# A hybrid RG-LRU and attention layer: own recurrent scans from zero in earlier steps, two operations per tile of y at the end

### What does this kernel compute?

```python
def linear_scan(a, u, h0):
    def combine(l, r):
        return l[0] * r[0], r[0] * l[1] + r[1]
    a_cum, b_cum = lax.associative_scan(combine, (a, u), axis=1)
    return a_cum * h0[:, None, :] + b_cum

def rglru_bidir(...):
    for d in range(2):
        a_c, u_c = rglru_coeffs(x_ctx, w_a[d], b_a[d], w_i[d], b_i[d], lam[d])
        a_l, u_l = rglru_coeffs(x_lat, w_a[d], b_a[d], w_i[d], b_i[d], lam[d])
        if d == 1:
            a_c, u_c, a_l, u_l = (jnp.flip(t, axis=1) for t in (a_c, u_c, a_l, u_l))
        h_c = linear_scan(a_c, u_c, h0)
        h_l = linear_scan(a_l, u_l, h_c[:, -1])
        ...
        y_lat = y_lat + h_l

# in token_mixer
rnn_l = jax.nn.gelu(xg) * y_l
out_l = jnp.concatenate([rms_norm(rnn_l, gn_rnn), rms_norm(a_l, gn_attn)], axis=-1) @ w_out
```

### What was edited?

The forward scan of the core's own tokens, from zero, is put into step 2, the backward one and their sum into step 3. Step 4 multiplies the sum by `gel` and scans the forward decays alone (input zero, first value 1), which gives the running product of the decays; step 5 multiplies that by `gel` and does the same backward; the last multiplication stands behind the steps. In each step the addition stands on VectorE between the gated input and the convolution. Behind the last state a tile of `y` is then `front = A_f * h_f + Y0` and `y = A_b * h_b + front`. The four attention halves that stood between the tiles of `y` follow behind them.

```diff
@@ -1502,6 +1502,41 @@
                     for t in range(RT):
                         dve.scalar_tensor_tensor(oT[:, t], oT[:, t], col("gn", RT + t), rst[:], ALU.mult, ALU.mult).then_inc(s_mn, 1)
 
+                def zero_row():
+                    return silu_c[:, 2 * KD:2 * KD + 1].broadcast_to([P, EXT - 1])
+
+                def own_scan(d, dst, inputs, first):
+
+                    w = (slice(1, EXT), slice(0, EXT - 1))[d]
+                    edge = (slice(0, 1), slice(EXT - 1, EXT))[d]
+                    v.did(dve.memset(dst[:, :, edge], first))
+                    for t in range(RT):
+                        u = inputs[:, t, w] if inputs is not None else zero_row()
+                        if d == 0:
+                            v.did(dve.tensor_tensor_scan(dst[:, t, w], a_own[0][:, t, w], u, first, ALU.mult, ALU.add))
+                        else:
+                            u = u[:, ::-1] if inputs is not None else u
+                            v.did(dve.tensor_tensor_scan(dst[:, t, w][:, ::-1], a_own[1][:, t, w][:, ::-1], u, first, ALU.mult, ALU.add))
+                    v.settle()
+
+                def own_part(j):
+
+                    if j == 2:
+                        dve.wait_ge(s_u, 4)
+                        own_scan(0, xg, u_own[0], 0.0)
+                    if j == 3:
+                        own_scan(1, mix_sq, u_own[1], 0.0)
+                        v.did(dve.tensor_tensor(xg[:], xg[:], mix_sq[:], ALU.add))
+                    if j == 4:
+                        v.did(dve.tensor_tensor(u_own[0][:], xg[:], gel[:], ALU.mult))
+                        own_scan(0, u_own[1], None, 1.0)
+                    if j == 5:
+                        v.did(dve.tensor_tensor(a_own[0][:], u_own[1][:], gel[:], ALU.mult))
+                        v.settle()
+                        own_scan(1, u_own[1], None, 1.0)
+                    if j == 6:
+                        v.did(dve.tensor_tensor(a_own[1][:], u_own[1][:], gel[:], ALU.mult))
+
                 def attention_half(m):
 
                     dve.wait_ge(s_att, m + 1)
@@ -1535,6 +1570,8 @@
                         scan(1)
                     if j == 1:
                         mean_mix(0)
+                    if j < UNITS - 1:
+                        own_part(j)
                     convolve(2 + j)
                     if j == UNITS - 1:
                         take_modulation()
@@ -1566,6 +1603,7 @@
                 dve.wait_ge(s_modx, 1)
                 v.did(dve.scalar_tensor_tensor(aff2[:], mod2[:, 2 * KD:3 * KD], 1.0, col("g2n", 0, KD), ALU.add, ALU.mult))
                 dve.wait_ge(s_xe, 16)
+                own_part(UNITS - 1)
                 for m in range(4):
                     attention_half(m)
                 input_scale(LAST_PASS)
@@ -1582,24 +1620,17 @@
                 v.did(dve.scalar_tensor_tensor(h_b[:], h[:, :, UNIT - 1], col("sel_b", 1), h_b[:], ALU.mult, ALU.add))
                 v.settle()
 
-                y, y_b = i_ring
-                dve.wait_ge(s_u, 4)
-                dve.wait_ge(s_gel, 1)
-                v.did(dve.tensor_copy(y[:, :, 0:1], h_f[:].unsqueeze(2)))
-                v.did(dve.tensor_copy(y_b[:, :, EXT - 1:EXT], h_b[:].unsqueeze(2)))
-                for t in range(RT):
-                    w = slice(1, EXT)
-                    v.did(dve.tensor_tensor_scan(y[:, t, w], a_own[0][:, t, w], u_own[0][:, t, w], h_f[:, t:t + 1], ALU.mult, ALU.add))
-                    w = slice(0, EXT - 1)
-                    v.did(dve.tensor_tensor_scan(y_b[:, t, w][:, ::-1], a_own[1][:, t, w][:, ::-1], u_own[1][:, t, w][:, ::-1], h_b[:, t:t + 1], ALU.mult, ALU.add))
-                    v.settle()
-                    v.did(dve.tensor_tensor(y[:, t], y[:, t], y_b[:, t], ALU.add))
-                    v.settle()
-                    dve.tensor_tensor(y[:, t], y[:, t], gel[:, t], ALU.mult).then_inc(s_rnn, 1)
-                    if t < 2:
-                        attention_half(4 + 2 * t)
-                        attention_half(5 + 2 * t)
-
+                y = i_ring[0]
+                front = {}
+                for i in range(RT + 1):
+                    if i < RT:
+                        front[i] = v.did(dve.scalar_tensor_tensor(u_own[0][:, i], a_own[0][:, i], h_f[:, i:i + 1], u_own[0][:, i], ALU.mult, ALU.add))
+                    if i >= 1:
+                        t = i - 1
+                        v.settle(front[t])
+                        dve.scalar_tensor_tensor(y[:, t], a_own[1][:, t], h_b[:, t:t + 1], u_own[0][:, t], ALU.mult, ALU.add).then_inc(s_rnn, 1)
+                for m in range(4, KD):
+                    attention_half(m)
                 add_square(1)
                 add_square(2)
                 add_square(3)
```

### What did one profiled run look like?

One profiled execution on the slowest core, in us unless ns is written; L12 is line 12 of the kernel. 1 busy time (PEld: TensorE's weight loads), 2 busy tenths in 40 slices (PEclk: granted clock), 3 DMA queues, 4 the chain that ended last, 5 costly groups with the idle time before them and its releaser, 6 DMA issues.

```text
span 629.3 us, 9809 instructions; the slowest of 8 cores (623.3 to 629.3 us)
## 1 busy us (share of the span) xinstructions
PE 551.3 (88%) x3824; PEld 494.4 (79%) x3824; DVE 459.2 (73%) x830; ACT 354.8 (56%) x578; POOL 142.8 (23%) x69
## 2 busy tenths in 40 slices
PE   2576999866999998899999988958999999999992
PEld 1224999865788787689888876848999999999991
DVE  1375879678788469899977889884676666776656
ACT  3613766354466979956696481556444555444532
POOL 0011155342000100000000000016455655556600
PEclk9975999986999999988888887869999999999997
DMA  8998468667000539456741591115555556555502
GB/s 249 346 321 284 129 184 228 189 143 234 1 2 2 201 100 314 162 163 200 234 167 59 162 326 58 68 34 167 193 180 179 188 171 198 184 185 170 165 1 67
DMA packets 24974, 103.93 MB, mean 165 GB/s; under 512 B 2528, under 2 KB 6624, under 8 KB 21856
## 3 DMA queue, kind: packets, MB, share of 16 engines
q1 hardware_dynamic: 22912, 95.97, 48.0%
q10 hardware_dynamic: 2016, 7.34, 4.2%
HBM read 99.09 MB, written 1.05 MB: 159 GB/s over the span
## 4 chain that ended last, share of the span: by engine, by line
PE 62%; DVE 16%; DMA 10%; ACT 8%; issue 3%; POOL 1%; SPq 0%; DVEq 0%; ACTq 0%; POOLq 0%
PE psum L1136 18%; PE psum L1013 12%; PE psum L1149 10%; DMA wmod<-in_w_mod 7%; PE psum L905 4%; PE psum L1044 4%; PE psum L1089 3%; PE psum L1024 2%; PE psum L991 2%; PE psum L970 2%; DMA x_tokens<-in_x_tokens 1%; DVE swapped L1255 1%; DVE turned L1252 1%; DVE row_max L1376 1%; DVE wxr_lo L1297 1%
## 5 line engine op out<-in xcount | busy, mean ns | idle before, releaser
L551 POOL TENSOR_TENSOR stream_lo<-stream_raw,stream_hi 128x1024 fp32r<-128x1024 f32 x41 | 99.3, 2442 | 284.5 <-DVE h_lo L1648 209.4
L1136 PE MATMUL psum<-h_hi,stream_hi 128*128 128x258 f32 x352 | 101.7, 289 | 7.0 <-DVE h_lo L1648 7.0
L1136 PE MATMUL psum<-h_lo,stream_hi 128*128 128x258 f32 x352 | 100.8, 286 | 0.0
L1136 PE MATMUL psum<-h_hi,stream_lo 128*128 128x258 f32 x352 | 100.8, 286 | 0.0
L1665 DVE TENSOR_TENSOR act<-silu_gate,conv_val 128x256 f32<-128x256 f32 x22 | 44.0, 1999 | 52.7 <-ACT silu_gate L847 52.5
L1136 PEld LDWEIGHTS psum<-h_hi,stream_hi 128*128 128x128 f32 x352 | 68.1, 193 | 7.7 <-issue 7.5
L798 ACT ACTIVATE stream_hi<-stream_raw 128x1024 fp32r<-128x1024 f32 x66 | 67.3, 1051 | 10.3 <-PE psum L1149 8.0
L1136 PEld LDWEIGHTS psum<-h_lo,stream_hi 128*128 128x128 f32 x352 | 68.5, 195 | 0.0
L1136 PEld LDWEIGHTS psum<-h_hi,stream_lo 128*128 128x128 f32 x352 | 68.0, 193 | 0.0
L1013 PE MATMUL psum<-x_unit_hi,wxr_hi 128*128 128x256 f32 x224 | 67.2, 300 | 0.0
L1013 PE MATMUL psum<-x_unit_hi,wxr_lo 128*128 128x256 f32 x224 | 66.4, 296 | 0.0
(11 more groups left out here) (290 smaller groups left out, 1369.9 us busy)
## 6 DMA issues: line engine op xcount, KB each, us to landing
stream_raw<-in_stream SPq DMA_DIRECT2D x66, 512.0 KB, 4.4
wmod_rest<-in_w_mod SPq DMA_DIRECT2D x8, 2048.0 KB, 10.9
win_raw<-in_w_in SPq DMA_DIRECT2D x14, 512.0 KB, 7.4
x_tokens<-in_x_tokens ACTq DMA_DIRECT2D x14, 512.0 KB, 6.3
x_unit<-in_x_units SPq DMA_DIRECT2D x7, 1024.0 KB, 13.3
wmod<-in_w_mod SPq DMA_DIRECT2D x3, 2048.0 KB, 27.9
gate_w<-in_gates SPq DMA_DIRECT2D x11, 512.0 KB, 8.7
x_own<-in_x_own SPq DMA_DIRECT2D x4, 1046.0 KB, 13.1
```

Of the source, the lines that this page charges most:

```text
L551: nc.gpsimd.tensor_tensor(s_lo[c][:], s_raw[raw_at(n)][:], s_hi[c][:].bitcast(F32), ALU.subtract).then_inc(s_slo["pool"], 1)
L1136: mm = pe.matmul(psum[:, bank, 0:EXT], w_part[c][:, kt, :], x_part[:, kt, :], start=(kt == 0 and w_part is s_hi and x_part is h2_hi), stop ...
```

### How fast was the old version?

| what | value |
|---|---|
| time, median of 3 runs | 630.18 us (630.03 to 630.57) |
| profiled execution, its own time | 631.07 us |
| span of its slowest core (core 4) | 629.3 us |
| spans of the other cores | 623.3 to 628.9 us |
| TensorE busy | 551.3 us, 88% |
| VectorE busy | 459.2 us, 73% |
| ScalarE busy | 354.8 us, 56% |
| steps 2 to 6, as projections on TensorE | 261.9 to 354.2 us |
| first tile of y done | 387.26 us |

### What did the forecast say?

TensorE was to bound the seven steps, VectorE and ScalarE the path from the seventh to y. The last state 3.2 us later, less 1.2 us gained, starts the recurrent products 2.0 us later: 631.5 us, range 630.2 to 632.6 us.

### Faster or slower?

Slower: a run takes 1.8% more time than it did.

The changed kernel took 641.94 us (median, 640.39 to 642.86) and the kernel before 630.11 us (629.30 to 630.57), four runs each: a ratio of 1.0179, 95% interval 1.0151 to 1.0207, 11.8 us between the medians. 631.5 us had been predicted.

The account below looks back on a forecast made before the run.

Parts of the forecast that it names:

- a step takes 20 us there, and VectorE waits in it: In the seven steps: TensorE bounds the path at 20 us a step, and VectorE's waits take 9.1 us of the added work.
- 3.2 us later: At the last state: 4.6 us of added work reach the seventh step, and short waits of 1.4 us together swallow some.
- summed as 13.7 us: VectorE work added in steps two to five: about 2.6 us in step two, about 3.7 us in each of the others.
- 1.2 us sooner: Behind the last state: three operations of at most 0.43 us replace the old path to the first tile of y.
- the 1.1 us: Before the recurrent products: about 1.1 us comes back if the attention products end later and close TensorE's idle gap.
- The way to a faster kernel: Own scans cost 2.5 us less than summed, products start on time, the gap before them closes: 629.1 us; chance of faster 0.11.

### Why was the prediction wrong?

**The main cause.** The kernel took 641.9 instead of 630.1 us because the added VectorE work makes VectorE the pace setter of the steps on every core whose TensorE runs them at its full clock. The change adds 13.5 us of work to VectorE in four steps. The prediction let waits of VectorE in those steps absorb most of it: 0.82, 3.10, 3.10 and 2.05 us, 9.1 us in all, read from a trace in which a step takes TensorE 20.0 us. Those waits exist only while TensorE is granted 0.81 of its clock. At 1.00 its work for a step is 17.5 us, VectorE's own is 16.93 us, and the added 3.6 us make a step of 20.56 us that VectorE sets. On a core with a clock of 1.00 in the steps, in both kernels on one chip, the last state came 13.2 us later with the change, and the core ended at 638.6 instead of 627.3 us. Six of eight cores were of that kind in the profiled run, and the slowest core is the time. With the added work alone, put into the old kernel on a chip where most cores had no long 0.81 stretch, it took 635.8 us against 620.9 us, and a core at a clock of 1.00 in the steps and 0.99 in the feed-forward part ended at 630.8 us.

**The step that failed** is "a step takes 20 us there, and VectorE waits in it": a condition of one trace was taken for a property of the kernel. The trace held the warning: 20.00 us of uninterrupted TensorE work at a granted clock of 0.81, beside a feed-forward part at 1.00. The sum for the other clock could have been made from it: scaled by the clock alone, 20.0 us become 16.2 us, an estimate (17.5 us were measured), and VectorE's own work of a step, 20.0 less 3.1 us of waiting, is 16.9 us, so that no wait is left. That would have been a second case with a price of some 10 us. The range of 630.2 to 632.6 us had no room for it.

**What held.** On cores with the 0.81 in the steps the waits did absorb most of the work. The last state was forecast 3.2 us later; on core 4 of the two traces on one chip it moved from 381.56 to 385.26 us, 3.7 us. Of these, 0.95 us were there before any of the added work: the fourth projection started at 277.84 and 278.79 us, and the seventh was as far apart (337.84 and 338.79 us). So the added work cost 2.75 us there. That core ended at 627.3 instead of 624.7 us. TensorE kept its 20.0 us a step there, as forecast.

**The sizes.** The added work was summed as 13.7 us; the four parts take 2.48, 3.63, 3.63 and 3.75 us in the trace of the changed kernel, 13.5 us. The first tile of y was to come 1.2 us sooner behind the state: 2.48 us became 1.28 us. The recurrent products before the sum of squares took 9.81 us at 0.81 where they had taken 10.95 us, part of it at 0.59. That is the 1.1 us which the prediction held possible if TensorE stood idle for less time before them, and it did, 1.41 instead of 2.18 us. But the change can't be given the credit for it: six of the eight cores of the kernel before had the 9.8 us already, two of the changed kernel took 11.1 us, and one core had 9.81 us behind an idle time of 2.66 us. With the new ending alone, the added work left out, the kernel took 618.4 us against 620.9 us, 2.6 us less by the ratio (1.1 to 4.2). So the gain is real, and about a fifth of the 13.2 us by which the added work makes the last state late on the cores that set the time.

**The way to a faster kernel** that the prediction named, with own scans cheaper than summed, did not come: they cost what the rows said.

**What stays open.** Which cores have the stretch early and which late isn't explained. In the first trace of the kernel before all eight had it early, in a second trace of the same kernel two had it late; with the change six of eight were late in both traces, and with half of the added work none. Up to an early start of the stretch (264 to 276 us) the operations are the same in all of these; the added work begins at about 281 us. That the change makes a late stretch more frequent is possible and wasn't tested. There is a hint on the other chip: ten runs of the kernel before had no core with a mean clock near 0.9, but two of four with the added work alone did, and four of nine with the new ending alone. The size of the loss hangs on this: on the cores with an early stretch the changed kernel ends near 627 us, so with all eight early, as in the trace that the prediction was read from, it might have come out near the forecast; no run shows that.

### What carries over to other kernels?

Idle time of an engine that waits for another is only as long as the other is slow: where TensorE's granted clock in a stage is below 1.00, work out the stage at 1.00 too before filling the idle time, and call a slot free only if it is free at both. Compare the two engines' own work per step (here 17.5 and 16.9 us), not their measured waits. And since the slowest core is the time, a cost that only some cores pay is paid in full.

### What did the runs show of the hardware?

- One long stretch at a granted clock of 0.81, between TensorE's two levels of 1.2 GHz (0.50) and 2.4 GHz (1.00), occurs on all cores in the traces of one chip, and on few of another, where the same kernel took 620.9 instead of 631.0 us. The cores came in pairs (4 and 5 early, 6 and 7 late), and a stretch lasted about 160 us wherever it began. Where it began early, at 264 to 276 us, TensorE was in its third projection; where it began late, at 364 us in the kernel before and at 375 to 379 us in the changed one, in the attention half of the output projection. With the added work alone it began on two cores at 344 us, in the seventh projection.
- It ended while TensorE went on working without a gap: 0.81 in 440 to 530 us and 1.00 in 540 to 600 us on core 7 of the changed kernel, both 100% busy.
- In the kernel before, where the stretch falls makes no difference to the time (624.7 to 626.9 us early, 626.0 and 627.3 us late): both stages are TensorE's at either clock, so the loss is the same in either. Once another engine sets the pace of one of them, it does.
